# Half-size gate pieces, pooled branch and output norm inside the delta stage, decays from two rounded products, later pool mixing, last expert rows in parts

**Trace summary.** The page is one execution under the profiler, slowest core; times in us unless marked ns, Lnnn a source line. Parts: engine busy times, 40 slices in busy tenths (PEclk is TensorE's granted clock), DMA queues, the critical chain, the costliest instruction groups (busy, mean ns, idle before and its releaser), DMA issues. The chain is left out here.

```text
span 959.9 us, 13391 instructions; the slowest of 8 cores (952.4 to 959.9 us)
## 1 busy us (share of the span) xinstructions
PE 788.7 (82%) x5080; PEld 557.2 (58%) x5080; DVE 567.1 (59%) x1249; ACT 261.9 (27%) x551; POOL 292.3 (30%) x295
## 2 busy tenths in 40 slices
PE   5999999999889779999888888867575767666685
PEld 4889999999876558888743773323222223222232
DVE  6636666679743547777632568374747474744344
ACT  5544334322333622322210232121212121110111
POOL 6611121210000055877400133423232334343410
PEclk9999999999979979999999898878888888888979
DMA  8015123322295701111769599999999999999994
GB/s 245 27 38 124 46 52 74 74 52 100 36 322 176 257 24 34 41 39 38 264 212 336 197 316 337 328 342 330 343 334 338 332 337 338 337 334 334 337 323 194
DMA packets 64039, 200.20 MB, mean 209 GB/s; under 512 B 31159, under 2 KB 37831, under 8 KB 45544
## 3 DMA queue, kind: packets, MB, share of 16 engines
q0 software_dynamic: 18432, 134.23, 41.2%
q1 hardware_dynamic: 36712, 62.90, 20.9%
q10 hardware_dynamic: 8832, 2.23, 1.1%
HBM read 193.79 MB, written 5.55 MB: 208 GB/s over the span
## 5 line engine op out<-in xcount | busy, mean ns | idle before, releaser
L1702 PE MATMUL peer_acc<-peer_rows,peer_diag 128*128 128x512 f32 x176 | 93.7, 692 | 38.5 <-ACT peer_diag L1742 38.5
L1702 PE MATMUL peer_acc<-kT,peer_diag 128*128 128x512 f32 x168 | 91.8, 696 | 39.7 <-ACT peer_diag L1742 39.7
L1702 PE MATMUL peer_acc<-vT,peer_diag 128*128 128x512 f32 x168 | 88.0, 672 | 33.3 <-ACT peer_diag L1742 33.2
L1702 PEld LDWEIGHTS peer_acc<-peer_rows,peer_diag 128*128 128x128 f32 x176 | 38.1, 222 | 93.8 <-issue 47.0
L1702 PEld LDWEIGHTS peer_acc<-kT,peer_diag 128*128 128x128 f32 x168 | 36.8, 226 | 93.1 <-ACT peer_diag L1742 49.7
L1702 PEld LDWEIGHTS peer_acc<-vT,peer_diag 128*128 128x128 f32 x168 | 35.5, 217 | 83.8 <-issue 42.1
L1737 ACT ACTIVATE peer_gelu<-peer_hid 128x4 f32<-128x4 f32 (+2 forms) x36 | 7.4, 205 | 280.4 <-DVE vT L1815 98.0
L1815 DVE SCALAR_TENSOR_TENSOR peer_rows<-peer_rows,h_own 128x1024 f32<-128x1024 f32 x44 | 53.2, 1226 | 51.0 <-DMA peer_rows<-in_peer_uv,peer_idx 50.9
L1815 DVE SCALAR_TENSOR_TENSOR vT<-vT,h_own 128x1024 f32<-128x1024 f32 x42 | 51.1, 1225 | 51.6 <-DMA vT<-in_peer_uv,peer_idx 51.5
L1815 DVE SCALAR_TENSOR_TENSOR kT<-kT,h_own 128x1024 f32<-128x1024 f32 x42 | 51.1, 1225 | 50.1 <-DMA kT<-in_peer_uv,peer_idx 50.1
L623 PE MATMUL kv_m<-hT_hi,wh 128*128 128x272 f32 (+1 forms) x336 | 78.5, 338 | 0.0
(11 more groups left out here) (369 smaller groups left out, 1435.6 us busy)
## 6 DMA issues: line engine op xcount, KB each, us to landing
own_wg<-in_w_gates SPq DMA_DIRECT2D x12, 1024.0 KB, 6.4
w_kv<-in_w_kv SPq DMA_DIRECT2D x15, 512.0 KB, 4.0
kT<-in_x SPq DMA_DIRECT2D x8, 512.0 KB, 9.5
vT<-in_w_branches SPq DMA_DIRECT2D x1, 4096.0 KB, 20.6
mix_w_out<-in_w_out SPq DMA_DIRECT2D x1, 4096.0 KB, 16.9
kT<-in_w_query SPq DMA_DIRECT2D x4, 1024.0 KB, 26.6
w_own<-in_w_own SPq DMA_DIRECT2D x6, 512.0 KB, 7.3
a_skewed<-room ACTq DMA_DIRECT2D x8, 272.0 KB, 4.4
```

The costliest lines, as they stand in the source:

```text
L1702: last = nc.tensor.matmul(ACC[:, c, :], DIAG[s % DIAGS][:], ROWS[s % RING][:, D + c * 512:D + (c + 1) * 512], start=False, stop=s == SLOTS ...
```

**Starting point.**

| | us |
|---|---|
| median of 3 runs | 962.69 (960.74 to 965.78) |
| the profiled execution's own time | 961.68 |
| its span, slowest core | 959.9 |
| spans of the 8 cores | 952.4 to 959.9 |
| granted TensorE clock of the 8 cores | 0.918 to 0.930 |
| busy: PE / DVE / ACT / POOL | 788.7 / 567.1 / 261.9 / 292.3 |
| DMA, read from memory | 193.79 MB |

**Reference program.**

```python
h = layer_norm(concat(meta, x))                      # 16 + 1024 rows, 1024 columns
xp, qkv, z, b_logit, a_logit, gate_pool, gate_delta = split(h @ w_in)
# branch A: windowed means (2, 4, 8, 16) minus xp, one 128x128 matrix per group
y_a = (pooled_mixed * pool_scale) @ w_br_pool
# branch B: gated delta rule in chunks of 64 tokens, 8 heads of 128
gcum = cumsum(g); diff = gcum[..., :, None] - gcum[..., None, :]
decay = where(causal, exp(diff), 0)
...                                                  # triangular solve, scan over 17 chunks
o = o * rsqrt(mean(o * o) + RMS_EPS) * onorm_g * silu(z)
y_b = o @ w_br_delta
mix = (sigmoid(gate_pool) * y_a + sigmoid(gate_delta) * y_b) @ w_out
h = layer_norm(ALPHA * h + mix)
# experts: 8 heads x top 16 of 16384, per token
act = gelu(u_tab[idx] . h) * softmax(score)
out = layer_norm(ALPHA * h + sum(act * v_tab[idx]))
```

**Modification.**

- Decays: `g` is split into a rounded part and its residue, GpSimd makes two products per part (ring of 3 buffers), and TensorE multiplies each by a rounded `upper` instead of one full fp32 matmul. They are placed at blocks 3, 5 and 7 instead of 5, 6 and 7.
- Gates: pieces are rounded and subtracted by halves, through four buffers each; the gates' loads are issued before the inverses' loads. The pool mixing runs four projections behind, the key and query factors move to other places, the constants are loaded first.
- Delta: the pooled branch (8 matmuls into banks `ya`), the outputs' mean square, scaling, transposition and product with `Z` move from the mix stage into the end of the delta stage. The clearing of `X1` and `X2` is spread. Half of `w_out` is loaded there.
- Mix: starts with the second branch. Four query tiles have room of their own instead of two.
- Experts: the last two slots are gathered by parts: u of both, v of slot 126, then two halves of v of slot 127.

```diff
-    DECAY_AT, GRAM_AT = (5, 6, 7), (2, 4, 6)
+    DECAY_AT, GRAM_AT = (3, 5, 7), (2, 4, 6)
+            nc.gpsimd.tensor_copy(g_hi[:], k["g"][:]).then_inc(sig["g_parts"], 1)
+            nc.gpsimd.tensor_copy(upper[:], k["upper"][:]).then_inc(sig["g_parts"], 1)
+            nc.gpsimd.tensor_tensor(g_lo[:], k["g"][:], g_hi[:].bitcast(F32), ALU.subtract).then_inc(sig["g_parts"], 1)
...
+            def decay_products(m, which):
+                for i, j in which:
+                    used = (2 * (SUBS * m + i) + j - DECAY_RING) // 2 + 1
+                    if used > 0:
+                        pool.wait_ge(sig["d_raw"], used)
+                    mul(product(m, i, j), masked(k["c_lower"], i), factor((g_hi[:].bitcast(F32), g_lo)[j], m, i)).then_inc(sig["gd"], 1)
+            first, second = ((0, 0), (0, 1), (1, 0)), ((1, 1), (2, 0), (2, 1))
+            decay_products(0, first)
             for m in range(PAIRS):
-                if m:
-                    pool.wait_ge(a_stored, 32 * m)
-                for i in range(SUBS):
-                    mul(part(i), masked(k["c_lower"], i), factor(k["g"], m, i)).then_inc(sig["gd"], 1)
+                decay_products(m, second)
+                if m + 1 < PAIRS:
+                    decay_products(m + 1, first)
...
-                nc.tensor.matmul(bank(decay_bank(m, i), i), k["upper"][:], part(i), start=True, stop=True).then_inc(sig["d_raw"], 1)
+                nc.tensor.matmul(bank(decay_bank(m, i), i), upper[:], product(m, i, 0), start=True, stop=False)
+                nc.tensor.matmul(bank(decay_bank(m, i), i), upper[:], product(m, i, 1), start=False, stop=True).then_inc(sig["d_raw"], 1)
...
+    SPLITS, SPLIT_BUFS = 2, 4
+    STEP = PER // SPLITS
+    MIX_LAG = 4
-        GHI, GLO = ([ph.sb(f"g{n}{u}", [P, PER, GATE], F32R) for u in range(2)] for n in ("hi", "lo"))
+        GHI, GLO = ([ph.sb(f"g{n}{u}", [P, STEP, GATE], F32R) for u in range(SPLIT_BUFS)] for n in ("hi", "lo"))
...
+            for g in range(len(load_at), PIECES_Z + PIECES_G):
+                load_gates(g)
             sp.wait_ge(k["z_stored"], 16 * SLOTS_16 * PAIRS)
             for c in range(2):
                 load_inverse(sp, k, io, c)
-            for g in range(len(load_at), PIECES_Z + PIECES_G):
-                load_gates(g)
...
-            dve.wait_ge(consts_in, 64)
...
+            def gate_hi(s):
+                at = s // SPLITS + PIECES_Z
                 act.wait_ge(g_in[at % GBUFS], 16 * (at // GBUFS + 1))
+                if s >= SPLIT_BUFS:
+                    act.wait_ge(sig["gates"], s - SPLIT_BUFS + 1)
+                nc.scalar.copy(GHI[s % SPLIT_BUFS][:], gate_part(s)).then_inc(sig["g_hi"], 1)
...
+            branch_a(range(1, 6))
+            for i in range(OWN_CHUNKS):
+                turn(i)
+            branch_a(range(6, NH * POOL_GROUPS))
...
-            for t in (*X1, *X2):
-                nc.vector.memset(t[:], 0.0).then_inc(sig["x_zero"], 1)
-            dve.wait_ge(sig["x_zero"], 4)
...
-            for c in range(NH):
-                for g in range(POOL_GROUPS):
-                    last = mm(YA[:, c, :], k["YP"][:, g, :], WP[:, g, c * 512:(c + 1) * 512], start=g == 0, stop=g == POOL_GROUPS - 1)
-            last.then_inc(sig["ya"], 1)
...
+            pool.wait_ge(sig["idx_late"], 4)
+            for i, s in enumerate(LATE_SLOTS):
+                pool.wait_ge(sig["v_used"], s - RING + 1)
+                nc.gpsimd.indirect_dma_start(ROWS[s % RING][:, 0:D], None, uv_of(D),
+                                             bass.IndirectOffsetOnAxis(ap=LATE[:, i:i + 1], axis=0)).then_inc(rows_in[s % RING], 16)
+            first, last = (ROWS[s % RING] for s in LATE_SLOTS)
+            nc.gpsimd.indirect_dma_start(first[:, D:], None, uv_of(D), bass.IndirectOffsetOnAxis(ap=LATE[:, 2:3], axis=0)).then_inc(late_in[0], 16)
+            for i in range(NH):
+                nc.gpsimd.indirect_dma_start(last[:, D + i * 512:D + (i + 1) * 512], None, uv_of(512),
+                                             bass.IndirectOffsetOnAxis(ap=LATE[:, 3 + i:4 + i], axis=0)).then_inc(late_in[1 + i], 16)
```

More of the change, by code:

```diff
@@ L859, in own_phase @@
         SA, SB = ph.sb("sum_a", [P, WIN]), ph.sb("sum_b", [P, WIN])
-        PL = [ph.sb(f"pooled{u}", [P, OWN]) for u in range(2)]
+        LATE_Q = GATES * TURN - SPLIT_BUFS - 1
+        PL = [ph.sb(f"pooled{u}", [P, OWN]) for u in range(POOL_GROUPS)]
         PW, scale = ph.sb("pool_w", [P, POOL_GROUPS, P]), ph.sb("pool_scale", [P, POOL_GROUPS])
@@ L893, in _ @@
             sp.dma_start(scale[:], io["pool_scale"]).then_inc(consts_in, 16)
-            for n in range(AHEAD + 1, BUFS):
+            for n in range(AHEAD, BUFS):
                 load_block(sp, k, io, "w_own", n)
@@ L925, in mix @@
                     pe.wait_ge(sig["mixed_read"], g)
[L926 removed]
+                nc.tensor.matmul(MP[:, 0:OWN], PW[:, g, :], PL[g][:], start=True, stop=True).then_inc(sig["mixed"], 1)
             def gate_z(g):
@@ L964, in _ @@
             pe.wait_ge(sig["h_lo"], 1)
[L965 to L968, removed]
+            for s in range(GATES * TURN):
+                g, at, u = s // TURN, s % TURN, s % SPLIT_BUFS
+                pe.wait_ge(sig["g_lo"], s + 1)
+                if s == 2:
                     turn_z(1)
-                if g < 2 and p % PARTS == 0:
+                if g < 2 and at == 0:
                     pe.wait_ge(sig["z_silu"], g + 1)
-                if g >= 2 and p % PARTS == 0:
+                if g >= 2 and at == 0:
                     pe.wait_ge(sig["sigmoid"], g - 1)
-                for i in range(PER):
-                    b = p % PARTS * PER + i
-                    last = mm3(nc, MG[g % 2][:], (h_hi[:, b, :], h_lo[:, b, :]), (GHI[p % 2][:, i, :], GLO[p % 2][:, i, :]), b == 0, b == DB - 1)
+                for i in range(STEP):
+                    b = at * STEP + i
+                    last = mm3(nc, MG[g % 2][:], (h_hi[:, b, :], h_lo[:, b, :]), (GHI[u][:, i, :], GLO[u][:, i, :]), b == 0, b == DB - 1)
                 last.then_inc(sig["gates"], 1)
@@ L1030, in _ @@
                     nc.scalar.copy(h_hi[:], k["hT_win"][:, :, LEAD:]).then_inc(sig["h_hi"], 1)
-            gate_hi(0)
+            for i in range(2):
+                gate_hi(i)
             for i in range(HEADS - 2, HEADS):
@@ L1034, in _ @@
             silu_z(1)
[L1035 to L1047, removed]
+            for i in range(2, SPLIT_BUFS):
+                gate_hi(i)
+            for s in range(GATES * TURN):
+                if s + SPLIT_BUFS < GATES * TURN:
+                    gate_hi(s + SPLIT_BUFS)
+                if s == LATE_Q:
+                    act.wait_ge(sig["ss_read"], 1)
+                    act.wait_ge(sig["setup"], 1)
+                    nc.scalar.activation(lnq[:], k["ssq"][:], ACT.Ln, bias=eps[:]).then_inc(sig["lnq"], 1)
+                if s == LATE_Q:
+                    act.wait_ge(sig["lnq"], 3)
+                    exp(eq[:], eq[:]).then_inc(sig["q_exp"], 1)
+                    exp(rq[:], lnq[:]).then_inc(sig["q_exp"], 1)
+                if s % TURN == TURN - 1:
+                    g = s // TURN
+                    act.wait_ge(sig["gates"], s + 1)
                     nc.scalar.activation(k["merge_gates"][:, g * GATE:(g + 1) * GATE], MG[g % 2][:], ACT.Sigmoid).then_inc(sig["sigmoid"], 1)
@@ L1285, in through_state, with branch_a, turn @@
                 return last
+            def branch_a(which):
+                for i in which:
+                    c, g = i // POOL_GROUPS, i % POOL_GROUPS
+                    mm(k["ya"][:, c, :], k["YP"][:, g, :], k["w_pool"][:, g, c * 512:(c + 1) * 512], start=g == 0, stop=g == POOL_GROUPS - 1)
+            def turn(i):
+                pe.wait_ge(sig["on"], i + 1)
+                for m in range(PAIRS):
+                    last = nc.tensor.transpose(TURNED[i][:, m * P:(m + 1) * P], k["O"][i][:, m * P:(m + 1) * P], k["ident"][:])
+                last.then_inc(sig["t"], 1)
             for stage, c in order:
@@ L1289, in _ @@
                 bx, bt, kt = BX[u], BT[u], k["KT"][:, c]
+                if (stage, c) == ("read", LAST):
+                    pe.wait_ge(sig["o"], 1)
+                    pe.wait_ge(k["w_pool_in"], 16)
+                    branch_a(range(1))
                 on = lambda *names: [pe.wait_ge(sig[x], n) for x in names]
@@ L1372, in _ @@
                     nc.scalar.activation(ET[u][:], BT[u][:, 0:W2], ACT.Exp).then_inc(sig["et"], 1)
+            squares(1)
+            act.wait_ge(sig["ms"], 1)
+            nc.scalar.activation(rms[:], ms[:], ACT.Sqrt).then_inc(sig["rms"], 1)
         @block.vector
@@ L1488, in _ @@
         def _(act):
-            for i in range(OWN_CHUNKS):
-                nc.scalar.activation(SQ[:, i], k["O"][i][:].rearrange("p (m e) -> p m e", e=HD), ACT.Square).then_inc(sig["sq"], 1)
-            act.wait_ge(sig["ms"], 1)
-            nc.scalar.activation(rms[:], ms[:], ACT.Sqrt).then_inc(sig["rms"], 1)
             for i in range(NH):
@@ L1529, in out @@
```

(34 more changed lines are left out.)

208 lines of the change are left out of this document (120 added, 88 removed), and 2 rows, old and new, of the table names.

**Estimate beforehand.** Four stretches each had their own limit, with transfers bounding the final gathers and PE's work counting in keys and values; 3.5 + 7 + 4.5 + 1 + 3 = 19 us, kept as 18.5, gave 944 us, range 936 to 953.

**Effect.** The kernel now needs 1.1% less time.

| | before | after |
|---|---|---|
| median of 4 runs, us | 961.72 (960.24 to 965.78) | 952.39 (952.06 to 952.82) |
| ratio | | 0.9894, 95% interval 0.9866 to 0.9922 |
| the profiled execution's own time / its span, slowest core | 961.68 / 959.9 | 952.06 / 950.4 |
| busy: PE / DVE / ACT / POOL | 788.7 / 567.1 / 261.9 / 292.3 | 783.7 / 571.0 / 264.4 / 320.1 |
| DMA, read from memory | 193.79 MB | 193.79 MB |

A forecast was written before the change was run, and what follows sets the result against it.

The forecast's parts named there:

- Decays from two rounded products: Keys and values: twelve decay matmuls, 9.7 us, take half as two rounded passes; about 3.5 us less if GpSimd keeps ahead.
- Finer gate pieces: Gates: half-size pieces in four buffers let PE run through; with exponentials moved and pooling not awaiting constants, 7 us.
- out of the middle: Gates: exponentials leave the middle of the stage, counted within the 7 us there.
- Spread clearing: Start of the delta stage: 1 us saved for the cleared tiles.
- The mix part: Delta and mix: five matmuls fill the wait for the last output and its norm; 4.5 us saved.
- Last rows by parts: The end: a half row fetched first hides the dot, activation and diagonal chain behind its other half; 3 us.
- Gathers at an earlier start might go slower: Gather stretch: 5% slower over some 390 us gives back 19 us, to 963 us; within 0.5% 0.04, slower 0.02.

**Why the kernel got 9.3 us faster and not 18.5.**

The main cause of the gain is the pooled branch of the mixer. Moved together with the outputs' norm from the mix stage into the end of the delta stage, its matmuls fill the wait for the last output and its norm: from that output to the second branch's first matmul it takes 7.86 us instead of 12.3 to 13.7. From the last output to the merged `h` the time fell from 46.25 to 41.65 us, and with the old delta and mix stages put back it was 46.85 us again. The main cause of the shortfall is ScalarE's serial work, table loads above all: in keys and values it turned the saving into a wait of 1.34 us in each of four rounds, 5.4 of the 9.2 us that are missing, and with the exponentials taken ahead of it that stage became 6 us shorter. Behind the gates it doubled the gap before the delta stage, from 1.56 to 3.13 us, and the delta stage then started at a lower clock. A second cause is the start of the own stage (the core's own projections and gates), where waits for weight blocks took the place of the wait that was removed.

Step by step, the prediction against what was found:

- *Decays from two rounded products save 3.5 us, because PE is the busiest engine there, if GpSimd keeps up.* Wrong in its outcome, and this step failed most. The work was saved and GpSimd kept up, but the stretch became 2.15 us longer. PE did set the pace before the change: in one round, from a third decay matmul to the next, it worked 27.96 of 28.33 us. What the step left out is a second chain, just as long. The third decay matmul of each pair of heads needs a bank that ScalarE's first exponential must have read; that exponential stood behind convolution (4.43 us), silu (1.05) and a table load (1.28), and PE came to the bank at just the moment when it was free. So when PE's work in a round fell to 27.11 us, the round stayed at 28.45 us, with 1.34 us of idle. Taking two of the three exponentials ahead of silu, nothing else changed, let the round fall to 26.87 us, with PE at work in all of it, and the stretch from first to last matmul from 198.2 to 192.6 us, 3.8 below the kernel before. PE's work in a round is then 1.1 us less than before the change, 4.4 us over four rounds: the forecast saving was there. By its time that kernel came to 0.9726 (0.9623 to 0.983) of the kernel before, against 0.9894 and 0.9888 for the change as made, but on another chip, so the stage is the surer measure.
- *Why longer, and not only the same.* The first of the four rounds is also later: on cores without a dip of the clock the first matmul that waits came 39.4 us after the stage's start, 38.4 before. Another 1.2 to 1.6 us on some cores belongs to a short fall of the granted clock (a mean of 0.79 from 64 to 72 us), which four of eight cores had after and two before, and which moves the median; why it hits one core and not another is open. The convolution beside GpSimd's products takes 4.79 us instead of 4.43, and 3.98 without any. The Trainium skill's page "SBUF — State Buffer", section "SBUF: two separate sides", says that VectorE operations with two operands in SBUF and GpSimd lock a shared pair of ports against each other for whole instructions; this trace agrees in that both get longer, the GpSimd product beside the convolution from 0.84 to 1.39 us. That convolution was as slow in the kernel with the exponentials moved, so it was not what made the wait.
- *Finer gate pieces save 7 us.* Half right, -4.15 us. The gates themselves ran in 27.5 us instead of 31.25, and the first gate matmul came 2.45 us sooner behind the last projection. The front of the stage gained nothing. With the pool mixing later and the constants first, the wait for a copy of ScalarE's fell from 4.47 to 1.32 us, but PE then waited 4.7 to 9.0 us for weight blocks instead of 1.2 to 2.8. The first block is issued 1.8 us later behind the constants, and PE arrives 3 us sooner; what each of the two contributes was not tested. And the exponentials "out of the middle" had to go somewhere: three table loads, 3.84 us, behind the last gate part made the gap before delta 3.13 us instead of 1.56.
- *Spread clearing saves 1 us at delta's start.* Measured 0.9, but by luck: the changed delta stage is 4 us shorter than the old one behind the old, short gap of PE, and only 0.9 behind the new one. The old delta stage took 137.45 us behind a gap of 1.56 us and 137.4 behind one of 3.15. The changed one, with the old gates put back, started at the full clock behind 1.56 us and took 133.5 us; behind the new gap it starts at a granted clock of 0.50 to 0.61, near or at the lower level of 1.2 GHz, and takes 136.55. (The old delta stage started at 0.64 to 0.77 even behind the short gap, with the clearing in its way.) With the query factors' table loads moved into the gates the gap went to 1.56 us again, the clock to 1.00 on five of eight cores and delta to 133.65 us: gap and clock go together on most cores, but three stayed at 0.76 to 0.87. The Trainium skill's page "TensorE: Matmul & The Clock Gate", section "What's actually happening", says that the engine is held at half clock unless its recent activity releases it; the 0.50 behind a gap of 3.19 us and the 1.00 behind one of 1.56 agree. But the gates then took 31.05 us, since PE waited 3.99 us for a residue behind those table loads, and the whole kernel 954.62 us beside 954.94. So most of the cost of the switches was moved, not removed: own and delta stages together were 1.8 us shorter than in the changed kernel beside it.
- *The mix part saves 4.5 us, since the pooled matmuls fill the wait for the last output and its norm.* Right: 4.6, all of it between the last output and the second branch.
- *Last rows by parts save 3 us.* Right in kind, too large: from the first index to the statistics 1.75 us, and 1.5 to 2.1 us by putting whole rows back. The chain of dot, activation and diagonal is hidden as said, but two slots' matmuls then wait in a row, 3.67 us instead of 1.98, behind the last data.
- *Gathers at an earlier start might go slower.* No sign of it: 336 GB/s and 0.99 in both kernels, and from the first index to the last dot 405.2 us after and 406.6 before. On one chip with four variants it was 402.4 to 403.3 us (medians of all cores), 403.1 in the one that on its cores with a high clock started earliest. Between chips it differs by 5 us, so only kernels on one chip are compared.

Own and delta stages together, added up core by core, are 219.5 us before the change and 216.1 after it. With the old own stage and the changed delta stage they are 216.0, on a chip where two kernels with both stages changed took 214.1 and 215.7 (two cores each). So beside the changed delta stage the new own stage is worth 0.3 to 1.9 us of the 7 forecast, unless ScalarE's switches find a place without cost. A kernel with both that and the exponentials moved was not tried.

**What to carry to other kernels.**

An engine that is busy 97% of a stage may share its pace with a second chain that is just as long and shows no wait yet: follow the loop, and waits that are almost zero, before counting saved work as saved time. When a producer is relieved, ask which engine released its buffers, and how far ahead of use. And a table load of ScalarE moved out of one wait is not gone: it needs a place where nobody waits for ScalarE, and a gap of TensorE costs a second time in the clock of the stage behind it.

**What the runs showed of the hardware.**

- A gap of 3.1 to 3.2 us of PE ahead of the delta stage was followed by a granted clock of 0.50 to 0.64 for 8 us and 0.64 to 0.84 for the next 8, worth about 3 of the stage's 136.5 us. Behind gaps of 1.56 us the same code started at 1.00 on five of eight cores with the query factors moved and at 0.76 to 0.87 on the other three; with the old gates put back it started at 1.00 on all three cores with a mean clock of 0.915 or more, at 0.89 on one core, and at 0.59 to 0.76 on the four cores that ran the rest of the stage at 0.90 too. So the gap alone does not decide it.
- A table switch took 1.28 us, with the next activation 1.29 us behind its start and the one before it ending 0.02 us ahead. The Trainium skill's page "ScalarE: Activation LUTs", section "What ACT_TABLE_LOAD costs", gives 1283 ns for the load, which agrees, and 2.66 us with a drain; in these rows no time of the drain is seen between silu, load and exponential, and the measurement decides.
- With the exponentials ahead of silu there are four table loads in a round of keys and values instead of two. ScalarE is busy 13.08 us of a round instead of 10.41, and the round is shorter all the same (26.87 us instead of 28.45), since nobody waits for ScalarE where the two new loads stand.
